# Reordering the first two expert jobs of a mixture-of-experts layer, with fewer unread products

### What is the reference?

```python
logits = hf @ w_router + b_router
top_v, top_e = lax.top_k(logits, 4); top_w = softmax(top_v)
def expert_block(xb, e):
    gu = xb @ w_gate_up[e] + b_gate_up[e]          # 1024 -> 2048
    gate, up = minimum(gu[:, 0::2], 7), clip(gu[:, 1::2], -7, 7)
    return ((up + 1) * gate * sigmoid(1.702 * gate)) @ w_down[e] + b_down[e]
out = zeros.at[row_tok].add(expert_block(xs, blk_e) * row_w)
x = x + gate2 * out
```

### What was edited?

- Job 0: the transposes of the routing weights come ahead of its ups and use a free bank; TensorE waits for VectorE's half of the tokens only before the fifth up; the third group of down-bias products moves behind job 0's ups and the next token transposes, and VectorE handles it after job 0's activations.
- Every turn: the first two ups of a job come ahead of the transposes of the last job's activations (`AHEAD = 2`); ScalarE copies tokens ahead of the gated activations.
- GpSimd's wait for the residual stores moves from ahead of its loop to just ahead of each `add_rows`.
- Unread products: 8 at the end of routing go, 20 ahead of job 0 become 5, 12 ahead of the loop go; where attention begins, 20 become 7, and the third group of scores comes ahead of them.

```diff
-            keep_busy(ps[2], 20)
+            scores(2)
+            te.wait_ge(*vec.at(f"k1_{NT - 1}"))
+            keep_busy(ps[3], 7)
             for u in units:
-                if u + 2 <= last:
+                if 2 < u + 2 <= last:
                     scores(u + 2)
...
-            for _ in range(8):
-                te.matmul(ps[4][:, 256:384], g.ones[:, :], g.ones[:, :], start=True, stop=True)
...
+    def first(self, name):
+        n, self.led = self.place[name] - self.led, self.place[name]
+        return self.sem, n
...
# TensorE
-            for _ in range(20):
+            for _ in range(5):
                 te.matmul(down_bank[2][:, 0:P], g.ones[:, :], g.ones[:, :], start=True, stop=True)
             te.wait_ge(x_in, 16)
             for i in range(2):
                 features(i).then_inc(*first_pe(f"xt{i}"))
+            for t in ts:
+                mm = te.transpose(down_bank[2][0:N_EXP, P * t:P * t + P], g.weight[:, t, :], g.ident[:, :])
+            mm.then_inc(*first_pe("wT"))
             te.wait_ge(*first_act.at("xh"))
-            te.wait_ge(*first_vec.at("xl"))
             for k in range(UP):
+                if k == SPARE:
+                    te.wait_ge(*first_vec.at("xl"))
                 te.wait_ge(raw_in[k], 16)
                 up(k, k).then_inc(used[k], 1)
-                if k == 0:
-                    for t in ts:
-                        mm = te.transpose(turn_bank[0][0:N_EXP, P * t:P * t + P], g.weight[:, t, :], g.ident[:, :])
-                    mm.then_inc(*first_pe("wT"))
+                if k == 1:
                     te.wait_ge(*first_act.at("wT"))
-                if k in (1, 4, 6):
-                    bias_down((k - 1) // 2 if k > 1 else 0)
+                    bias_down(0)
+                if k == 5:
+                    bias_down(1)
             te.wait_ge(x_in, 32)
             features(0).then_inc(*first_pe("xt2"))
             features(1).then_inc(*pe.credit())
-            te.wait_ge(*first_vec.at("gb5"))
-            for _ in range(12):
-                te.matmul(down_bank[2][:, 0:P], g.ones[:, :], g.ones[:, :], start=True, stop=True)
+            bias_down(2)
             with te.Fori(0, last) as turn:
-                activations_turned(turn, pe)
+                te.wait_ge(*vec.before("ad2", turn))
+                te.wait_ge(*act.before("xh", turn))
                 for k in range(UP):
+                    if k == AHEAD:
+                        activations_turned(turn, pe)
                     te.wait_ge(*loaded(up_slot(k), turn))
...
                 te.wait_ge(*vec.before("y", turn))
+                te.wait_ge(*first_vec.at("gb7"))
                 for q in range(DOWN):
...
# ScalarE, in the loop: the token copy "xh" moves ahead of the three gated activations
...
# GpSimd
-            po.wait_ge(out_set, 16 * NT)
             with po.Fori(0, last) as turn:
...
                 tick(1)
+                po.wait_ge(out_set, 16 * NT)
                 add_rows(g, po, g.row_now[0:CAP, 0:1], y_out)
+            po.wait_ge(out_set, 16 * NT)
             po.wait_ge(*last_vec.at("y"))
...
# VectorE, ahead of its loop: the bias units of groups 0 and 1, job 0's bias adds and
# activations, the token copy, and only then the bias units of group 2
+            biases(0)
+            biases(1)
...
+            features_copy().then_inc(*vec.first("y"))
+            biases(2)
```

More of the change, by code:

```diff
@@ L1804, in __init__ @@
     def __init__(self, sem, order):
-        self.sem, self.place, self.n, self.done = sem, {s: i + 1 for i, s in enumerate(order)}, len(order), 0
+        self.sem, self.place, self.n, self.done, self.led = sem, {s: i + 1 for i, s in enumerate(order)}, len(order), 0, 0
         assert len(self.place) == self.n
@@ L2161, in phase_experts @@
         pe = Turns(g.sem(ctx, "m_pe"), ["tr0", "tr1", "xt0", "xt1"])
-        act = Turns(g.sem(ctx, "m_act"), ["aT", "quarter", "gc0", "gc1", "gc2", "xh", "y"])
+        act = Turns(g.sem(ctx, "m_act"), ["aT", "quarter", "xh", "gc0", "gc1", "gc2", "y"])
         vec = Turns(g.sem(ctx, "m_vec"), ["aT", "ad0", "ad1", "ad2", "uc0", "ac0", "uc1", "ac1", "uc2", "ac2", "row", "xl", "share", "goal", "yw", "y"])
@@ L2172, in phase_experts @@
         x_in, y_out = g.x_in, g.sem(ctx, "y_out")
-        first_pe = g.steps(ctx, "first_pe", ["xt0", "xt1", "wT"] + names("bd{}", 3) + ["xt2"])
-        first_act = g.steps(ctx, "first_act", ["xh", "wT", "quarter", "gc0", "gc1", "gc2"])
-        first_vec = g.steps(ctx, "first_vec", ["y", "xl"] + [x for i in range(2 * NT) for x in (f"gb{i}", f"xb{i}")] + names("ad{}", G) + [x for b in range(G) for x in (f"uc{b}", f"ac{b}")])
+        first_pe = g.steps(ctx, "first_pe", ["xt0", "xt1", "wT", "bd0", "bd1", "xt2", "bd2"])
+        first_act = g.steps(ctx, "first_act", ["xh", "wT"])
+        first_vec = g.steps(ctx, "first_vec", ["y", "xl"] + [x for i in range(2 * NT) for x in (f"gb{i}", f"xb{i}")])
+        AHEAD = 2
         last_pe = g.steps(ctx, "last_pe", ["tr0", "tr1", "d"])
@@ L2377, in _ @@
             for t in ts:
-                mm = sc.copy(g.wT[N_EXP * t:N_EXP * t + N_EXP, :], turn_bank[0][0:N_EXP, P * t:P * t + P])
+                mm = sc.copy(g.wT[N_EXP * t:N_EXP * t + N_EXP, :], down_bank[2][0:N_EXP, P * t:P * t + P])
             mm.then_inc(*first_act("wT"))
             sc.wait_ge(*pool.credit())
-            quarter().then_inc(*first_act("quarter"))
+            quarter().then_inc(*act.first("quarter"))
             load_bias(g, sc, bass.ds(sc.value_load(g.table[0:1, 2:3], min_val=0, max_val=N_EXP - 1), 1))
+            sc.wait_ge(*first_pe.at("xt2"))
+            features_copy().then_inc(*act.first("xh"))
             for b in range(G):
[L2384 to L2387, removed]
+                sc.wait_ge(*vec.before(f"ad{b}", 0))
+                gated(b).then_inc(*act.first(f"gc{b}" if b < G - 1 else "y"))
             with sc.Fori(0, last) as turn:
@@ L2394, in _ @@
                 load_bias(g, sc, bass.ds(expert(sc, turn + 2), 1))
+                sc.wait_ge(*pe.at("xt0", turn))
+                features_copy().then_inc(*act("xh"))
                 sc.wait_ge(*vec.before("ac2", turn))
@@ L2398, in _ @@
                     gated(b).then_inc(*act(f"gc{b}"))
-                sc.wait_ge(*pe.at("xt0", turn))
-                features_copy().then_inc(*act("xh"))
                 sc.wait_ge(*vec.at("share", turn))
@@ L2504, in _, with biases @@
             features_copy().then_inc(*first_vec("xl"))
[L2505 to L2510, removed]
+            def biases(group):
+                for i, (t, n) in list(enumerate(bias_units))[G * group:G * group + G]:
+                    ve.wait_ge(*first_pe.at(f"bd{group}"))
+                    if i >= 2:
+                        ve.wait_ge(*first_vec.at(f"xb{i - 2}"))
+                    biased(i, t, n)
+            biases(0)
+            biases(1)
+            ve.wait_ge(*act.before("quarter", 0))
             ve.wait_ge(used[UP - 1], 1)
             for b in range(G):
-                added(b).then_inc(*first_vec(f"ad{b}"))
+                added(b).then_inc(*vec.first(f"ad{b}"))
             for b in range(G):
[L2515 to L2518, removed]
+                ve.wait_ge(*act.before(f"gc{b}", 0))
+                clipped(b).then_inc(*vec.first(f"uc{b}"))
+                ve.wait_ge(*vec.before(f"uc{b}", 0))
+                activated(b).then_inc(*vec.first(f"ac{b}"))
             ve.wait_ge(*pe.credit())
-            features_copy().then_inc(*vec.credit())
+            features_copy().then_inc(*vec.first("y"))
+            biases(2)
             with ve.Fori(0, last) as turn:
```

### Where does the old version spend its time?

How to read it: one execution, slowest core, us unless ns; L and a number is a source line. 1 busy time by engine, 2 the same in 40 slices (tenths; PEclk the granted TensorE clock), 3 DMA queues, 4 the chain that set the end, 5 groups by cost and what they waited for, 6 DMA issues and landing times.

```text
span 1709.3 us, 45092 instructions
## 1 busy us (share of the span) xinstructions
PE 1644.1 (96%) x19176; PEld 917.2 (54%) x19176; DVE 569.1 (33%) x1333; ACT 431.1 (25%) x869; POOL 280.9 (16%) x355
## 2 busy tenths in 40 slices
PE   7999897899999989899999999999999999999996
PEld 5658797587888853343443344344344334334434
DVE  0539374655335542321221122132122112213212
ACT  3343333575223410211211111111121111111111
POOL 4000530101000020221212212212211221221211
PEclk9999999999999989999999999999999999999998
DMA  9760000222232389899999999999999999999993
GB/s 368 303 250 1 2 5 4 85 95 93 104 99 99 128 334 359 320 399 387 400 405 385 405 400 391 390 406 397 387 401 400 384 402 406 396 394 402 398 351 126
DMA packets 87472, 489.70 MB, mean 286 GB/s; under 512 B 15092, under 2 KB 17201, under 8 KB 34503
## 3 DMA queue, kind: packets, MB, share of 16 engines
q1 hardware_dynamic: 77260, 470.76, 69.3%
q0 software_dynamic: 7504, 16.80, 4.2%
q10 hardware_dynamic: 2636, 1.08, 0.3%
HBM read 478.61 MB, written 19.55 MB: 291 GB/s over the span
## 4 chain that ended last, share of the span: by engine, by line
PE 60%; issue 2%; DMA 1%; DVE 1%; ACT 0%; POOL 0%; POOLq 0%; ACTq 0%; DVEq 0%
PE bank L2260 37%; PE bank L2271 19%; PE bank L2251 1%; PE bank L2284 1%; DMA out_dram<-sb_x 1%; PE bank L2272 1%; PE bank L2261 1%; PE bank L2299 0%; DVE sb_biased L2463 0%; PE bank L2294 0%; DVE sb_y L2482 0%; POOL sb_bias L2418 0%; POOLq L2152 0%; ACT sb_bias L2362 0%; ACT sb_xT L2351 0%
## 5 line engine op out<-in xcount | busy, mean ns | idle before, releaser
L2260 PE MATMUL bank<-sb_w_raw,sb_xT 128*32 128x512 f32 x4608 | 670.2, 595 | 2.5 <-ACT sb_xT L2351 1.4
L2261 PE MATMUL bank<-sb_w_raw,sb_xT 128*32 128x512 f32 x1536 | 669.8, 595 | 0.0
L2260 PEld LDWEIGHTS bank<-sb_w_raw,sb_xT 128*32 128x32 f32 x4608 | 186.2, 110 | 452.5 <-issue 447.7
L2271 PE MATMUL bank<-sb_w_raw,sb_aT 128*32 128x256 f32 x4608 | 339.6, 381 | 2.0 <-DVE sb_aT L2460 2.0
L2272 PE MATMUL bank<-sb_w_raw,sb_aT 128*32 128x256 f32 x1536 | 339.2, 381 | 0.0
L2463 DVE TENSOR_TENSOR sb_biased<-bank,sb_bias 128x512 f32<-128x512 f32 x96 | 60.4, 685 | 611.4 <-PE bank L2261 558.6
L2271 PEld LDWEIGHTS bank<-sb_w_raw,sb_aT 128*32 128x32 f32 x4608 | 188.5, 110 | 131.7 <-DVE sb_y L2482 2.3
L2362 ACT COPY sb_bias<-sb_last_quarter 32x1536 f32<-32x1536 f32 x32 | 47.0, 1468 | 496.3 <-POOL sb_last_quarter L2419 496.3
L2272 PEld LDWEIGHTS bank<-sb_w_raw,sb_aT 128*32 128x32 f32 x1536 | 166.8, 110 | 0.0
L2261 PEld LDWEIGHTS bank<-sb_w_raw,sb_xT 128*32 128x32 f32 x1536 | 166.6, 110 | 0.0
L2414 POOL TENSOR_TENSOR sb_tick<-sb_ones 128x1 f32<-128x1 f32 x93 | 34.3, 368 | 582.3 <-DVE sb_y L2482 247.5
(11 more groups left out here) (495 smaller groups left out, 2223.7 us busy)
## 6 DMA issues: line engine op xcount, KB each, us to landing
sb_w_raw<-in_w_gate_up_dram SPq DMA_DIRECT2D x256, 1024.0 KB, 17.7
sb_w_raw<-in_w_down_dram SPq DMA_DIRECT2D x128, 1024.0 KB, 19.2
sb_ring<-in_w_in_dram SPq DMA_DIRECT2D x7, 2048.0 KB, 13.2
sb_x<-in_ada_w_dram SPq DMA_DIRECT2D x8, 1024.0 KB, 9.3
sb_mod<-in_ada_w_dram SPq DMA_DIRECT2D x8, 1024.0 KB, 8.1
sb_ring<-in_ada_w_dram SPq DMA_DIRECT2D x6, 1024.0 KB, 15.5
sb_x<-in_x_dram SPq DMA_DIRECT2D x2, 2048.0 KB, 10.0
sb_ring<-in_w_out_dram SPq DMA_DIRECT2D x2, 2048.0 KB, 7.7
```

The lines of the kernel that those rows point to most:

```text
L2260: te.matmul(up_bank[r][at, :], g.xT[:, k, at], g.w_raw[:, s, 512 * r:512 * r + 512], start=first, stop=last)
L2261: mm = te.matmul(up_bank[r][CAP:P, :], g.xT[:, k, STRIP * r:STRIP * r + STRIP], g.w_raw[:, s, 512 * G:2048], start=first, stop=last)
L2271: te.matmul(down_bank[j][at, 0:256], g.aT[:, k, at], g.w_raw[:, s, 1024 * r + 256 * j:1024 * r + 256 * j + 256], start=first, stop=last)
```

### How long did it take before?

| | before |
|---|---|
| median of 3 runs | 1704.19 us (1699.39 to 1704.52) |
| profiled execution | 1711.19 us, span 1709.3 us |
| mean granted TensorE clock | 0.985 |
| TensorE matmul busy | 1644.1 us (96%) |
| DMA, mean rate | 286 GB/s, 489.70 MB in all |
| transposes at the start of attention, unread products after them | 345.54 to about 350 us |
| routing ends, experts begin | about 616 us |

### Faster or slower?

Run time went down by 0.64%.

| | before | after |
|---|---|---|
| median of 6 runs | 1701.54 us (1699.39 to 1704.52) | 1691.98 us (1689.23 to 1694.97) |
| ratio to before | | 0.9936, 95% interval 0.9921 to 0.9951 |
| profiled execution, span | 1711.19 us, 1709.3 us | 1690.92 us, 1689.1 us |
| mean granted clock | 0.985 | 0.988 |
| DMA, mean rate | 286 GB/s | 290 GB/s |

The change is 9.6 us faster by the medians, 8.3 to 13.4 us by the interval. The two spans differ by 20.2 us, but the profiled execution of before lies 9.7 us above that kernel's own median, so the traces have to be compared stage by stage.

A forecast was written before the change was run, and what follows sets the result against it. TensorE sets the pace from turn 2 at 32.85 us a turn; of nearly 20 us gained, waits for loads leave some 14, besides about 1.5 us where attention begins. Forecast 1688 us, range 1681 to 1697.

The forecast's parts named there:

- the stalls would go: Turns 0 and 1: without stalls turn 2 would have started at 721.5, not 730.76 us, a gain of 9.3 us.
- the gap between job 0 and turn 0: TensorE's gap before turn 0 shrinks from 5.7 to 2.3 us, as two ups run while activations form: 3.4 us.
- DMA would give part of it back: Last turns: DMA, slower than TensorE by about 0.7 us a turn, makes them wait; some 14 of 20 us remain.
- 2.6 us to spare: End of before: landing time 27.7 us against a slot free for about 30.3 us, some 2.6 us short of waiting.
- nearly 20: TensorE's expected total gain in us from job 0's ups, the gap before turn 0 and the early stalls.
- the forecast's estimate of 11: DMA starts 3 us earlier and was partly idle around turn 1; this gives it back about 11 us.
- the eight products behind the routing: Before the expert stage: the eight unread products end 3 us after routing needs them.
- the 7 us that job 0 was to gain: Job 0's ups end 7 us earlier through fewer unread products, earlier transposes and the moved bias group.
- about 1.5 us in attention: Where attention begins, ahead of the expert turns: a gain of about 1.5 us.
- The feared way to a slower end: Fewer unread products keep the granted clock lower through job 0; its ups take 21 us more, about 1709 us; slower: chance 0.02.

### Why was the prediction right, and where it was not?

The forecast was 1688 us, within 1681 to 1697; measured were 1691.98 us. The gain was smaller than forecast: 16.2 us from the base of 1704.19 then known, against 9.6 us by the medians of six runs, at most 13.4 by the interval.

**The main cause.** The change takes away nearly all the stalls that TensorE had in the first two expert jobs. From the start of the expert stage to the token transposes of turn 1 the traces show 102.3 us before and 85.0 after, 17.3 us less. The end moves by less, because the weights set a second limit: with part of the weight loads left out from turn 1 on, the rest of the changed kernel takes 988.5 us instead of 993.9, and the wait for weights is gone. So 5.4 us of the 17.3 are given back in the last third of the run, in the seven turns that take longer than 32.85 us. In before the same lighter loads bring nothing (1700.85 us, ratio 0.9986 with an interval that holds 1): none of before's turns grew so late in the run.

**Right: the stalls would go.** The forecast put 9.3 us on turns 0 and 1, 3.4 us on the gap between job 0 and turn 0. Job 0, from the first unread product to the next token transposes, fell from 33.0 us (617.12 to 650.12) to 28.1 (610.13 to 638.20), 4.9 us; the gap from 5.7 to 2.4 us; the remaining 9.1 us came from turns 0 and 1. Of these, 7.6 are turn 1's, whose bias adds waited for GpSimd. In before GpSimd may enter its loop only after the 13.2 us of stores, takes another 10.2 and 8.9 us in which it waits for nothing that the profile shows, and spreads the bias at 686.22 us; in after it does so at 660.35. The other 1.5 are turn 0's, where the granted clock of before was 0.79 from 656 to 664 us, after a wait of 2.1 us. With the wait for the residual stores put back in the changed kernel, 8.2 us of the 17.3 return in turn 1: about half of the gain on TensorE is that one wait. The other half is the rest of the change; its parts (the order of the work, the unread products) were not tried one by one.

**Right: DMA would give part of it back.** The landing time of a weight piece rises over the run, since DMA is the slower of the two: 7.7 to 27.7 us in before, 12.5 to 29.5 in after. The forecast set the limit at 30.3 us, one turn less one product; the chain of after shows waits where a load took 30.2 to 30.7 us. It said that about 6 us of the gain would be lost so; 5.4 were. That this agrees so well is in part luck. The forecast set the median landing at the end of before, 27.7 us, against the limit, and so found 2.6 us to spare; but the limit binds the longest load. Of before's gate and up loads issued from 1590 us on:

```profile
DMA to landing us min/median/max: 26.1/27.4/29.7
```

So before ended only 0.6 us short of waiting. TensorE also gained 17.3 us here, not nearly 20, and the two errors offset each other. What DMA regained comes out near the forecast's estimate of 11: 17.3 less 0.6 less 5.4 is 11.3 us, an estimate too. DMA moves 396 GB/s at a share of 1.01 from 732 to 1552 us. The Trainium skill (Perfetto Trace Analysis, Engine Utilization) says that one core's 16 DMA engines together are bound at about 435 GB/s, and that a core that is active alone can pull more than its 358 GB/s share of HBM bandwidth, with about 120% as the practical ceiling. The trace agrees: its 8 us from 1168 us on move 429 GB/s.

**Wrong: the eight products behind the routing.** The forecast counted 3 us for them, because they ended at 615.9 us and VectorE at 613.0. They were hidden: the expert stage begins 4.1 us after VectorE's last routing instruction in before, and 4.7 us after it in after, where TensorE idles 5.4 us instead. From the last transposes of the attention probabilities to the experts, the five traces that have the eight products take 224.7 to 225.5 us, and the three without them 224.7 to 225.3. This is the term that was mis-sized, from 3 us to nothing that these traces show, and with it the 7 us that job 0 was to gain (4.9 measured).

**Right: about 1.5 us in attention.** From its first scores to those transposes the five traces with the old order and 20 unread products take 51.3 us, the three with the new order and 7 take 49.6.

**The base.** The forecast stood on a median of three runs, 1704.19 us; six runs give 1701.54. Over 21 later runs before took 1698.7 to 1710.4 us. The trace that the sum was read from has its first scores at 341.17 us, the latest of the eight traces (333.6 at the earliest), in a part that no kernel here changes. From the base of six runs the same gain of 16.2 us would have given 1685.3 us, so the base that was 2.7 us high brought the forecast nearer to the result. The range of 16 us was needed.

**The feared way to a slower end did not come.** Job 0's ups at the lower clock would have cost 21 us. With 5 unread products instead of 20, the ups' second group of products starts 0.76 us after the first, and the next ones follow at 0.43 us: the clock had risen within the first group. With the wait put back, in another trace, two groups took 0.86 us each. From 618 us on the granted clock of after is 1.00.

**What stays open.** The stages add up to more than the runs show. 17.3 us in the experts and 1.7 in attention, less 5.4 for the weights, make 13.6 us; the medians give 9.6, the interval ends at 13.4. With the lighter loads in both kernels the same gap stands: 13.4 us by their medians, 16.3 on TensorE up to turn 1 and 1.7 in attention by the traces. And moving the wait alone, in before, took 7.6 us out of turn 1 but 2.7 us off the median. The executions of one kernel spread more than that remainder. Their times go with the mean granted clock: of 21 runs of before the two fastest (1698.7 us) had 0.994 and the slowest (1710.4 us) 0.986. What moves either between executions was not settled.

### What carries over to other kernels?

Where loads run ahead of the compute engine, follow the landing time of a load through the run, not only the waits: a time that grows shows which engine is really slower, and the distance of the longest load, not of the median, to the limit (slot free to slot needed) says how much of a compute-side saving can reach the end. A stall early in the run can be the time in which DMA builds its lead, so removing it need not move the end by as much. Before taking out filler products, look at what ends last beside them: here the next stage began no earlier without them.

### What did the runs show that was not expected?

- A mean DMA share can hide a hole, and a share is not a rate. In the 76 us from 640 us on, before shows a share of 0.89 at 328 GB/s; but that is 0.96 at 360 GB/s up to 696 us, then 8 us at 0.19 and 56 GB/s, in which DMA had caught up (its loads then landed in 7.7 us). The stretch that lies the same way ahead of turn 1 in after (616 to 692) has no such hole and moves 389 GB/s at 0.98, 4.6 MB more. That is some 12 us of DMA time at 396 GB/s (an estimate), about what DMA regained. And a share of 1.01 to 1.02 was 426 GB/s in after (616 to 624) and 334 in before (704 to 712).
- The change makes a small new hole for DMA. The third bias group now comes late on VectorE, the last residual stores wait for it, and the weight loads behind them on the same queue wait too. The sync queue's waits and the stage 644 to 652 of after, with the columns as above, show it; mending it was not tried.

```profile
SPq L2236 <- DVE sb_x L2509: 8.1, 2, 7.2
...
644.00:652.00 8.00, 8.00 (x78) 2.76 (x74) 4.56 (x11) 0.66 (x2) 0.18 (x1) 1.00 0.81 315
```

- The stages ahead of attention, which no kernel here changes, took 333.6 to 341.2 us in eight executions: 7.6 us, almost as much as the measured gain.
